# Paged attention: cache blocks fetched page by page into 16 partitions each, and the forget-gate sums of the sample moved out of its stage

## The chip, the cores and the metric

The kernel runs on one core of a Trainium2 chip. The metric is the device time of one execution in microseconds (us). PE is the matrix engine (PEld its weight loads), DVE the vector engine, ACT the scalar engine, POOL GpSimd and SP SyncE, which does no arithmetic here and only issues transfers.

## The reference, cut to what matters

The program is a two-layer language model over a prompt of 1024 tokens and a sample batch of 8 sequences with 8 new tokens each; the sample sequences have 1024 cached tokens in a paged cache (pages of 128 tokens, a page table of 8 pages a sequence). Layer 0 mixes with "fox" attention (8 heads of 64) and an RWKV-7 scan, layer 1 with a gated delta rule; each is followed by a feed-forward net. The change touches fox attention alone:

```python
q = rmsnorm(q, q_gain); k = rmsnorm(k, k_gain)
logf = log_sigmoid(fl + b_f)                   # forget gate of each token and head
F = cumsum(logf)                               # over the keys: cached ones first, then the new ones
s = q @ k.T / 8 + F[query] - F[key]            # causal
o = softmax(s) @ v * sigmoid(og)
# sample: k, v and logf of the past come from cache[page_table[b]]: 8 pages of 128 keys a sequence
```

Outputs are also the normalized keys (`fk`), the values (`fv`) and `logf` (`flf`) of all tokens. The maximum over the keys is subtracted before the exponential, so the sum of a query's own row drops out of the softmax.

## The kernel before

The program is a row of phases, each with its own instruction streams for the five engines, and between two phases all engines meet. Fox attention is three phases of the even layer.

`fox_prep` (lines 1196 to 1384) goes through nine tiles of 128 tokens (the ninth, with 64, is the sample). For each tile: `load` brings queries and keys (`pf`), ACT squares them, DVE sums and means, POOL takes the power -1/2 (`rstd`), DVE scales (`qn`, line 1378) and makes the output keys (`ko`, line 1383), PE transposes `qn`, ACT copies the result to `qk` or, for the sample, to `qTs` and `kTs`. `ko` has two buffers: the product of tile i waits until the store of tile i-2 has landed. SP's queue stands in program order: loads of four tiles, the values `v` and the output gates `sog` (lines 1250 to 1253, 4.3 MB), then for each tile its next load and its store; after the first store come the copy of the values to the output `fv` (line 1259), the `logf` outputs and the prompt's sums `fd` (line 1264). ACT applies the sigmoid to `sog` between the tiles (line 1322).

`fox_prompt` (1388 to 1626) makes four turns of two heads, each turn over eight query tiles from the longest (1024 keys) to the shortest: score (PE), `decay` (DVE: score minus F, and the row's extreme, line 1589), exponential (ACT), transposes of the probabilities in chunks of four key tiles (`turn`, line 1503), copies to SBUF by ACT and DVE, values (PE). A query tile with more than four key tiles has two chunks, and the transposes of the second wait for the copies of the first. F of the turn's two heads stands in one of two buffers, loaded by SP with a broadcast to 128 partitions (`decays_in`, line 1433). SP's queue here: F of turns 0 and 1, three cache blocks for the sample, 64 small loads of cached `logf` pages (line 1450), then F of turns 2 and 3:

```python
            decays_in(0)
            decays_in(1)
            ...
            for j in range(3):
                for g in range(NPG):
                    sp.dma_start(kv[j][:, g, :], pools[j % 2][bass.ds(page_of(j // 2 * NPG + g), 1)]
                                 .rearrange("o p c -> p (o c)")).then_inc(kv_in[j][g // HALF], 16)
            for n in range(NB * NPG):
                sp.dma_start(lp[:, n % NPG, n // NPG * H:(n // NPG + 1) * H],
                             pool_lf[bass.ds(page_of(n), 1)].rearrange("o p h -> p (o h)")).then_inc(l_in, 16)
            decays_in(2)
            decays_in(3)
```

`fox_sample` (1629 to 1920) takes the sequences one after the other. A cache block is the keys (even j) or values (odd j) of one sequence: 2.1 MB, eight pages, each fetched by one transfer of 128 partitions by 2 KB; there are five buffers for blocks (`SLOTS`). SP reads the page number from the table, then issues (`load`, line 1685). PE transposes the keys (`turn_keys`, which waits for each half of a block), scores, DVE's `decay` (line 1897), ACT's exponential, PE's transposes and products with the values, then the gate. The sums F of all 64 sequence-heads are made at the start of this phase: transposes of the `logf` pages, two scans (lines 1880 and 1883), a store to memory by ACT (1837) and eight loads by POOL's queue, which broadcast each row to 8 partitions (`fs_F`, line 1716); the first `decay` waits for all of it through POOL's addition in line 1720.

Of the kernel before, what the change touches and what calls it, by code (L numbers as in the profile page):

```python
# [1195 lines left out]
def fox_prep(nc, C, p, q_gain, k_gain, b_f, qk, sog, qTs, kTs, lfs, fk, fv, flf, v, v_in, fd):  # L1196
# [7 lines left out]
    with Phase(nc, "fxp") as ph:  # L1204
        pf = ph.sb("pf", [P, RING, 2 * FOX_W])
        gains, gcol = ph.sb("gains", [P, DH]), ph.sb("gcol", [P, 2])
        bf = ph.sb("bf", [P, H])
        sq = ph.sb("sq", [P, 2, 2 * H * DH])
# [3 lines left out]
        qn = ph.sb("qn", [P, 2, 2 * H, DH])  # L1212
        ko = ph.sb("ko", [P, 2, H, DH])
        FT = ph.sb("FT", [NT * H, P])
        ps = [ph.ps(f"ps{b}", [P, H, P]) for b in range(2)]
# [3 lines left out]
        (gains_in, gcol_in, fv_out, sog_in, fl_in, zeroed, nabbed, logged, lf_done, before_done, lf_out, summed, F_done,  # L1219
         F_out, squared, meaned, rooted, scaled, ko_done, turned, stored, dve_step, act_step) = (ph.sem(s) for s in (  # L1220
             "gains_in", "gcol_in", "fv_out", "sog_in", "fl_in", "zeroed", "nabbed", "logged", "lf_done", "before_done",
# [8 lines left out]
        def _(sp):  # L1230
# [13 lines left out]
            with nc.allow_non_contiguous_dma(reason="a gain per partition"):  # L1244
# [5 lines left out]
            sp.dma_start(v[:], p[0:SEQ, 2 * FOX_W:3 * FOX_W].rearrange("(t p) c -> p t c", p=P)).then_inc(v_in, 16)  # L1250
            sp.dma_start(sog[:, 0:NT, :], p[0:SEQ, 3 * FOX_W:4 * FOX_W].rearrange("(n p) c -> p n c", p=P))\
                .then_inc(sog_in, 16)
            sp.dma_start(sog[:NS, NT, :], p[SEQ:, 3 * FOX_W:4 * FOX_W]).then_inc(sog_in, 16)
            for i in range(N):
# [3 lines left out]
                if i == 0:  # L1258
                    sp.dma_start(fv, p[:, 2 * FOX_W:3 * FOX_W]).then_inc(fv_out, 16)
# [5 lines left out]
            sp.wait_ge(F_out, 16)  # L1265
            sp.wait_ge(fv_out, 16)
# [4 lines left out]
        @block.gpsimd  # L1271
        def _(pool):
            pool.memset(fl[:], 0.0).then_inc(zeroed, 1)
            pool.memset(before[:, :, 0], 0.0).then_inc(zeroed, 1)
            for i in range(N):
                r = rows_of(i)
                pool.wait_ge(meaned, i + 1)
                pool.tensor_tensor(rstd[:r, i, :], ms[:r, i, :], C["half"][:r, :2 * H], ALU.pow).then_inc(rooted, 1)

        @block.scalar  # L1280
        def _(act):
# [34 lines left out]
            for i in range(N):  # L1316
                store(i)
                if i + RING < N:
                    square(i + RING)
                if i + RING == N:  # L1320
                    act.wait_ge(sog_in, 32)
                    act.activation(sog[:, 0:NT, :], sog[:, 0:NT, :], ACT.Sigmoid)
                    act.activation(sog[:NS, NT, :], sog[:NS, NT, :], ACT.Sigmoid)

        @block.tensor
        def _(pe):
# [15 lines left out]
            for i in range(N):  # L1342
                turn(i)

        @block.vector
        def _(dve):
# [26 lines left out]
            for i in range(N):  # L1373
# [10 lines left out]
                if i + AHEAD < N:  # L1384
                    mean(i + AHEAD)


def fox_prompt(nc, C, v, v_in, qk, sog, mixT, fd, page_table, table, table_in, pool_lf, lp, l_in, pools, kv, kv_in):
# [10 lines left out]
    HALF = NPG // 2  # L1399
    with Phase(nc, "fx") as ph:  # L1400
        mask = ph.sb("mask", [P, P])
        F = ph.sb("F", [P, 2, 2, SEQ])
# [7 lines left out]
        F_in = [ph.sem(f"F_in{b}") for b in range(2)]  # L1410
# [21 lines left out]
        def _(sp):  # L1432
            def decays_in(i):
                if i >= 2:
                    sp.wait_ge(decayed, 2 * NT * (i - 1))
                for q in range(2):
                    sp.dma_start(F[:, i % 2, q, :], fd[2 * i + q].partition_broadcast(P)).then_inc(F_in[i % 2], 16)
            sp.dma_start(table[:], page_table.rearrange("b n -> (b n)").unsqueeze(0)).then_inc(table_in, 16)
            decays_in(0)
            decays_in(1)  # L1440
            sp.wait_ge(table_in, 16)

            def page_of(n):
                return sp.value_load(table[0:1, n:n + 1], min_val=0, max_val=N_POOL - 1)
            for j in range(3):
                for g in range(NPG):
                    sp.dma_start(kv[j][:, g, :], pools[j % 2][bass.ds(page_of(j // 2 * NPG + g), 1)]
# [2892 lines left out]
```

## Time and profile before

| | us |
|---|---|
| median of 3 runs (lowest, highest) | 4276.6 (4276.11, 4279.38) |
| profiled execution, its own time | 4274.75 |
| span of the profiled execution | 4273.0 |
| preparation, prompt, sample (of the span) | 56, 191, 160 |

The three phases are 407 us of the span, about a tenth; the change does not reach the others. All times below are counted from the span's start. A row of a timeline gives the start, the duration, the engine (SPq, ACTq: an issue of a transfer), the line, the tensors and, in brackets, the idle time before it with what ended it. A row of windows gives a stretch, the busy time of PE, PEld, DVE, ACT and POOL in that order (instructions in brackets), the granted share of PE's clock, the share of time in which the 16 DMA engines were busy, and GB/s.

### The profile page before, as it was taken

What the parts mean: (1) busy time and instruction counts of PE and PEld (TensorE: products, weight loads), DVE (VectorE), ACT (ScalarE), POOL (GpSimd) and SP (SyncE); (2) the same over time, 40 slices, a digit from 0 to 9 for tenths busy, and PEclk for the clock granted to TensorE, in tenths of its full rate; (3) what the DMA queues carried; (4) which work ended last, traced back from release to release, by engine and by line L of the source; (5) the groups of instructions that cost most, each with busy time, mean ns of one, the idle gap of its engine ahead of it and who ended that gap; (6) DMA issues with size and microseconds to landing.
All of it is one profiled execution on the core that took longest, in us unless ns stands there. A gap on an engine that the chain in (4) does not pass through costs nothing. (4 is left out here: it accounts for less than half of the span.)

```text
span 4273.0 us, 64986 instructions
## 1 busy us (share of the span) xinstructions
PE 3641.8 (85%) x24116; PEld 3465.6 (81%) x24116; DVE 2250.5 (53%) x4052; ACT 899.2 (21%) x1696; POOL 1264.1 (30%) x1003
## 2 busy tenths in 40 slices
PE   8998588874656979999998899858876799999997
PEld 8998377753434979999997899847776799999996
DVE  3155678634332166656555765147754266565654
ACT  2000233214322021111111222024441111111113
POOL 4221233323120242323231332224433333232321
PEclk9999689966877989999999999968887899999998
DMA  5254211016046121111110222223232111111111
GB/s 180 77 157 149 90 44 44 7 26 212 23 94 216 52 68 35 50 39 49 39 49 14 69 91 71 83 65 84 60 84 65 34 55 49 39 47 41 42 36 51
DMA packets 368619, 297.26 MB, mean 70 GB/s; under 512 B 101808, under 2 KB 327216, under 8 KB 367974
## 3 DMA queue, kind: packets, MB, share of 16 engines
q1 hardware_dynamic: 318888, 235.25, 19.0%
q10 hardware_dynamic: 48412, 57.72, 4.0%
q0 software_dynamic: 1152, 2.12, 0.4%
q8 instruction: 99, 1.62, 0.2%
q14 instruction: 68, 0.55, 0.0%
HBM read 222.70 MB, written 74.29 MB: 70 GB/s over the span
## 5 line engine op out<-in xcount | busy, mean ns | idle before, releaser
L992 PE MATMUL fup_acc<-ffn_high,fup_wh 128*128 128x364 f32 (+1 forms) x2112 | 699.9, 331 | 45.4 <-POOL fup_wl L916 25.6
L993 PE MATMUL fup_acc<-ffn_low,fup_wh 128*128 128x364 f32 (+1 forms) x2112 | 698.7, 331 | 0.0
L994 PE MATMUL fup_acc<-ffn_high,fup_wl 128*128 128x364 f32 (+1 forms) x2112 | 696.2, 330 | 0.0
L992 PEld LDWEIGHTS fup_acc<-ffn_high,fup_wh 128*128 128x128 f32 x2112 | 400.6, 190 | 47.7 <-POOL fup_wl L916 40.1
L1173 DVE TENSOR_TENSOR trunk_xT<-fup_dn,trunk_xT 128x364 f32<-128x364 f32 x528 | 282.6, 535 | 255.6 <-PE fup_dn L1024 255.6
L993 PEld LDWEIGHTS fup_acc<-ffn_low,fup_wh 128*128 128x128 f32 x2112 | 400.7, 190 | 0.0
L994 PEld LDWEIGHTS fup_acc<-ffn_high,fup_wl 128*128 128x128 f32 x2112 | 400.7, 190 | 0.0
L1022 PE MATMUL fup_dn<-fup_gh,fup_dh 128*128 128x364 f32 (+1 forms) x1056 | 346.9, 328 | 0.0
L1023 PE MATMUL fup_dn<-fup_gl,fup_dh 128*128 128x364 f32 (+1 forms) x1056 | 345.9, 328 | 0.0
L1024 PE MATMUL fup_dn<-fup_gh,fup_dl 128*128 128x364 f32 (+1 forms) x1056 | 345.4, 327 | 0.0
L335 PE MATMUL p_acc<-p_wh,even_in_high 128*128 128x296 f32 (+1 forms) x936 | 282.1, 301 | 10.2 <-DVE even_in_low L374 7.5
L336 PE MATMUL p_acc<-p_wl,even_in_high 128*128 128x296 f32 (+1 forms) x936 | 282.3, 302 | 0.0
L337 PE MATMUL p_acc<-p_wh,even_in_low 128*128 128x296 f32 (+1 forms) x936 | 281.2, 300 | 0.0
L1079 ACT ACTIVATE fup_conv<-fup_hp,fup_cur 128x1024 f32<-128x1024 f32 x88 | 109.5, 1244 | 574.3 <-DVE fup_hs L1148 574.3
L1161 DVE SCALAR_TENSOR_TENSOR fup_conv<-fup_hp,fup_cur,fup_conv 128x1024 f32<-128x1024 f32 x176 | 225.3, 1280 | 3.1
L933 POOL COPY fup_cur<-ffn_taps 128x4 f32 (+1 forms) x88 | 16.5, 188 | 711.1 <-DVE fup_conv L1162 711.1
L916 POOL TENSOR_TENSOR fup_wl<-fup_ws,fup_wh 128x1024 fp32r<-128x1024 f32 x88 | 211.3, 2401 | 7.1
L1145 DVE TENSOR_TENSOR fup_hp<-fup_acc,fup_rs 128x364 f32<-128x364 f32 (+1 forms) x264 | 125.4, 505 | 159.7 <-PE fup_acc L994 145.7
L992 PE MATMUL gqkv_acc<-odd_in_high,gqkv_wh 128*128 128x364 f32 (+1 forms) x576 | 191.3, 332 | 20.4 <-DVE odd_in_low L1116 17.9
L1023 PEld LDWEIGHTS fup_dn<-fup_gl,fup_dh 128*128 128x128 f32 x1056 | 198.7, 188 | 0.0
L1022 PEld LDWEIGHTS fup_dn<-fup_gh,fup_dh 128*128 128x128 f32 x1056 | 198.1, 188 | 0.1
L1024 PEld LDWEIGHTS fup_dn<-fup_gh,fup_dl 128*128 128x128 f32 x1056 | 198.0, 187 | 0.0
(718 smaller groups left out, 8109.2 us busy)
## 6 DMA issues: line engine op xcount, KB each, us to landing
fup_ws<-in_ffn_w_up SPq DMA_DIRECT2D x88, 512.0 KB, 4.0
fup_ds<-in_ffn_w_down SPq DMA_DIRECT2D x22, 1024.0 KB, 5.9
ev<-p_o ACTq DMA_DIRECT2D x104, 148.0 KB, 1.8
p_ws<-in_ev_w_in SPq DMA_DIRECT2D x12, 1184.0 KB, 7.1
qkv<-gqkv_conv ACTq DMA_DIRECT2D x24, 544.0 KB, 2.7
gqkv_ws<-in_od_w_in SPq DMA_DIRECT2D x24, 512.0 KB, 4.1
fox_kv<-in_cache_fox_k SPq DMA_DIRECT2D x40, 256.0 KB, 3.0
fox_kv<-in_cache_fox_v SPq DMA_DIRECT2D x40, 256.0 KB, 3.0
```

Of the source, the lines that this page charges most:

```text
L335: pe.matmul(ps, xh[:, k, cols], wh[:, b, k], start=(k == 0), stop=False)
L336: pe.matmul(ps, xh[:, k, cols], wl[:, b, k], start=False, stop=False)
L337: mm = pe.matmul(ps, xl[:, k, cols], wh[:, b, k], start=False, stop=(k == KD - 1))
L916: pool.tensor_tensor(wl[:, b], ws[:, b], wh[:, b], ALU.subtract).then_inc(low, 1)
L992: pe.matmul(ps, wh[:, b, k], xh[:, k, c0:c0 + w_], start=(k == 0), stop=False)
L993: pe.matmul(ps, wh[:, b, k], xl[:, k, c0:c0 + w_], start=False, stop=False)
L994: mm = pe.matmul(ps, wl[:, b, k], xh[:, k, c0:c0 + w_], start=False, stop=(k == KD - 1))
L1022: pe.matmul(ps, dh[:, s, cols], gh[:, s, c0:c0 + w_], start=(s == 0), stop=False)
L1023: pe.matmul(ps, dh[:, s, cols], gl[:, s, c0:c0 + w_], start=False, stop=False)
L1024: mm = pe.matmul(ps, dl[:, s, cols], gh[:, s, c0:c0 + w_], start=False, stop=(s == 1))
L1161: dve.scalar_tensor_tensor(cp, hp[:, b, j:j + SEQ], cur[:, b, j:j + 1], cp, ALU.mult, ALU.add)
L1173: dve.tensor_tensor(xT[:, t, c0:c0 + w_], dn[m % 2][:, :w_], xT[:, t, c0:c0 + w_], ALU.add).then_inc(added, 1)
```

## The change

- A cache block is laid out otherwise: a page goes to 16 partitions (page g to 16g to 16g+15), each of which gets eight consecutive keys, 16 KB in one run. A block is still eight transfers of one page by SP (`load_block`), 256 KB each. Six buffers stand in place of five, and a block has one semaphore in place of two for its halves. The order of the keys inside a block changes, so the sums F are stored in that order.
- The cached `logf` pages come by one indirect transfer that POOL issues in `fox_prep` (64 partitions by 4 KB); their sums are made there: a reduction, three small PE products, eight scans of 128 and a reordering copy on DVE, after the last tile. The sums are stored at the start of `fox_prompt` (nine stores by SP) and loaded in `fox_sample` for each sequence by SP: four transfers of 16 partitions by 4 KB into one of three buffers. The 64 small loads, the eight broadcast loads of POOL and what was computed at the start of `fox_sample` are gone.
- In `fox_prep` the loads of `v` and `sog` move behind the store of tile 5, together with F of turns 0 and 1 of the prompt (2.1 MB as written), and so ahead of the stores of tiles 6 to 8; the sigmoid moves behind the tiles. The copy of the values to `fv` moves to `fox_prompt`, behind three cache blocks.
- In `fox_prompt` PE's scores of tile n+2 are cut into two parts, each issued behind one chunk of `turn(n)`.

```diff
@@ fox_prep @@
+        pages = ph.sb("pages", [NB * NPG, 1], I32)
+        lf2, one_row = room[2][:NB * NPG, 2 * FOX_W:2 * FOX_W + PAGE * H], ph.sb("one_row", [NB * NPG, PAGE])
...
             load(3)
-            sp.dma_start(v[:], p[0:SEQ, 2 * FOX_W:3 * FOX_W].rearrange("(t p) c -> p t c", p=P)).then_inc(v_in, 16)
-            sp.dma_start(sog[:, 0:NT, :], p[0:SEQ, 3 * FOX_W:4 * FOX_W].rearrange("(n p) c -> p n c", p=P))\
-                .then_inc(sog_in, 16)
-            sp.dma_start(sog[:NS, NT, :], p[SEQ:, 3 * FOX_W:4 * FOX_W]).then_inc(sog_in, 16)
+            sp.dma_start(pages[:], page_table.rearrange("b (g o) -> (b g) o", o=1)).then_inc(pages_in, 16)
+            sp.dma_start(table[:], page_table.rearrange("b n -> (b n)").unsqueeze(0)).then_inc(rows_in, 16)
             for i in range(N):
                 if i + RING < N:
                     load(i + RING)
                 store(i)
                 if i == 0:
-                    sp.dma_start(fv, p[:, 2 * FOX_W:3 * FOX_W]).then_inc(fv_out, 16)
...
+                if i + RING == N:
+                    sp.dma_start(v[:], p[0:SEQ, 2 * FOX_W:3 * FOX_W].rearrange("(t p) c -> p t c", p=P))\
+                        .then_inc(v_in, 16)
+                    sp.dma_start(sog[:, 0:NT, :], p[0:SEQ, 3 * FOX_W:4 * FOX_W].rearrange("(n p) c -> p n c", p=P))\
+                        .then_inc(sog_in, 16)
+                    sp.dma_start(sog[:NS, NT, :], p[SEQ:, 3 * FOX_W:4 * FOX_W]).then_inc(sog_in, 16)
+                    sp.wait_ge(F_out, 16)
+                    for t in range(2):
+                        for q in range(2):
+                            sp.dma_start(F[:, t, q, :], fd[2 * t + q].partition_broadcast(P)).then_inc(F_in[t], 16)
...
                 pool.tensor_tensor(rstd[:r, i, :], ms[:r, i, :], C["half"][:r, :2 * H], ALU.pow).then_inc(rooted, 1)
+                if i == 2:
+                    pool.wait_ge(pages_in, 16)
+                    pool.indirect_dma_start(lf2[:], None, pool_lf, bass.IndirectOffsetOnAxis(ap=pages[:, 0:1], axis=0))\
+                        .then_inc(gathered, 16)
...
+            dve.wait_ge(gathered, 16)
+            dve.tensor_reduce(tot[:], lf2.rearrange("p (k h) -> p h k", h=H), AX.X, ALU.add).then_inc(totalled, 1)
+            dve.wait_ge(past_summed, 1)
+            dve.tensor_scalar(Fn[:], psF[:H, P:P + NS], -1.0, None, ALU.mult)
+            dve.tensor_tensor(nex[:], tot[:], psF[:NB * NPG, 0:H], ALU.subtract).then_inc(prior_done, 1)
+            for h in range(H):
+                ins = dve.tensor_tensor_scan(Fc[:, h], one_row[:], lf2.rearrange("p (k h) -> p h k", h=H)[:, h],
+                                             nex[:, h:h + 1], ALU.mult, ALU.subtract)
+            dve.tensor_copy(Fs.rearrange("p h (j s) -> p h s j", s=16), Fc.rearrange("p h (s j) -> p h s j", s=16))
...
@@ fox_prompt @@
-            decays_in(0)
-            decays_in(1)
...
-            for n in range(NB * NPG):
-                sp.dma_start(lp[:, n % NPG, n // NPG * H:(n // NPG + 1) * H],
-                             pool_lf[bass.ds(page_of(n), 1)].rearrange("o p h -> p (o h)")).then_inc(l_in, 16)
-            decays_in(2)
-            decays_in(3)
+            for b in range(NB):
+                sp.dma_start(past[b], Fs[b * NPG:(b + 1) * NPG].rearrange("p h (j s) -> p (h j) s", s=16))\
+                    .then_inc(fs_out, 16)
+            sp.dma_start(new, Fn[:]).then_inc(fs_out, 16)
+            for j in range(3):
+                load_block(sp, j, blocks, table, kv, kv_in)
+            sp.dma_start(fv, p[:, 2 * FOX_W:3 * FOX_W]).then_inc(fv_out, 16)
+            for i in range(2, turns):
+                sp.wait_ge(decayed, 2 * NT * (i - 1))
+                for q in range(2):
+                    sp.dma_start(F[:, i % 2, q, :], fd[2 * i + q].partition_broadcast(P)).then_inc(F_in[i % 2], 16)
...
             for n in range(U):
-                turn(n)
-                if n + 2 < U:
-                    score(n + 2)
+                for c in range(2):
+                    turn(n, c)
+                    if n + 2 < U:
+                        score(n + 2, c)
                 value(n)
                 turn_gate(n)
...
+def load_block(sp, j, blocks, table, kv, kv_in):
+    slot = j % len(kv_in)
+    for g in range(NPG):
+        n = j // 2 * NPG + g
+        page = sp.value_load(table[0:1, n:n + 1], min_val=0, max_val=N_POOL - 1)
+        sp.dma_start(kv[slot][16 * g:16 * g + 16, :], blocks[j % 2][bass.ds(page, 1)].rearrange("o s c -> s (o c)"))\
+            .then_inc(kv_in[slot], 16)
...
@@ fox_sample @@
-    SLOTS = 5
+    SLOTS, FR = 6, 3
...
-            for j in range(3, 2 * NB):
-                load(j)
+            for i in seqs:
+                sp.wait_ge(F_clear, 1 if i == 0 else min(i, FR - 1) + 2)
+                if i >= FR:
+                    sp.wait_ge(maxed, i - FR + 1)
+                for m in range(4):
+                    pair = past[i * H + 2 * m:i * H + 2 * m + 2]
+                    sp.dma_start(F[32 * m:32 * m + MR, i % FR, :PAST], bc(pair, 1, TS)).then_inc(F_in[i % FR], 16)
+                if i == 0:
+                    sp.wait_ge(F_clear, 2)
+                    for m in range(4):
+                        sp.dma_start(FN[32 * m:32 * m + MR], bc(new[2 * m:2 * m + 2], 1, TS)).then_inc(FN_in, 16)
+                for j in (2 * i + 3, 2 * i + 4):
+                    if j < 2 * NB:
+                        load(j)
...
-            pool.wait_ge(F_out, 16)
-            for h in range(H):
-                r = 32 * (h // 2) + TS * (h % 2)
-                pool.dma_start(F[r:r + TS], fds.rearrange("(b h) k -> h b k", h=H)[h].partition_broadcast(TS))\
-                    .then_inc(F_in, 16)
-            pool.wait_ge(F_in, 16 * H)
-            pool.tensor_tensor(F[:, :, PAST:], F[:, :, PAST:], bc(causal[:], 1, NB), ALU.add).then_inc(F_set, 1)
...
-                if m == 0:
-                    landed(pe, 2 * i, c)
+                if u == 0:
+                    landed(pe, 2 * i)
...
+            def bar(i):
+                dve.wait_ge(F_in[i % FR], 64 * (i // FR + 1))
+                dve.tensor_tensor(F[:, i % FR, PAST:], FN[:, i * TS:(i + 1) * TS], causal[:], ALU.add).then_inc(F_set, 1)
```

## Rows read from the trace of the kernel before

**Rows 1.** Windows of the three phases: preparation, prompt, sample.
```profile
973.00:1029.00 56.00, 17.96 (x76) 14.20 (x76) 31.08 (x50) 26.69 (x33) 29.80 (x11) 0.50 0.70 239
1029.00:1220.00 191.00, 133.12 (x1088) 87.36 (x1088) 79.13 (x217) 78.15 (x185) 35.40 (x66) 0.86 0.19 58
1220.00:1380.00 160.00, 95.63 (x1126) 71.25 (x1126) 42.09 (x77) 33.17 (x65) 15.07 (x16) 0.78 0.72 187
```
**Rows 2.** Waits in the prompt: engine, line, released by: us, times, longest.
```profile
DVE fx_sc L1589 <- POOL fx_F L1471: 34.3, 2, 24.8
...
PE fx_psT L1512 <- ACT fx_pT L1559: 15.4, 16, 2.9
```
**Rows 3.** Timeline of SP's issues in the prompt.
```profile
1029.67 1.76 SPq L1437 DMA_DIRECT2D fx_F<-fox_decay  x4
...
1059.73 70.58 SPq L1450 DMA_DIRECT2D fox_lp<-in_cache_fox_logf  x64
1130.35 1.85 SPq L1437 DMA_DIRECT2D fx_F<-fox_decay  x4
```
**Rows 4.** Timeline of DVE, first decay of turn 0 and of turn 2.
```profile
1035.99 1.23 DVE L1589 CUSTOM_DVE_ANT_0 fx_sc<-fx_S,fx_F 128x1024 f32<-128x1024 f32 x1 [9.52 <-POOL fx_F L1471]
...
1136.57 1.23 DVE L1589 CUSTOM_DVE_ANT_0 fx_sc<-fx_S,fx_F 128x1024 f32<-128x1024 f32 x1 [24.76 <-POOL fx_F L1471]
```
**Rows 5.** Windows of the prompt: turn 1 and turn 2.
```profile
1075.60:1113.20 37.60, 29.91 (x272) 20.04 (x270) 19.65 (x54) 19.16 (x46) 7.63 (x14) 1.00 0.07 5
...
1136.60:1177.40 40.80, 34.28 (x268) 22.23 (x270) 19.77 (x54) 19.17 (x46) 8.85 (x17) 0.86 0.03 9
```
**Rows 6.** Timeline of DVE in the preparation: tiles 3, 5 and 8.
```profile
1008.38 0.69 DVE L1383 TENSOR_TENSOR fxp_ko<-fxp_qn,fxp_gains 128x512 f32<-128x512 f32 x1 [6.23 <-DMA out_fk<-fxp_ko]
...
1015.66 0.69 DVE L1383 TENSOR_TENSOR fxp_ko<-fxp_qn,fxp_gains 128x512 f32<-128x512 f32 x1
...
1025.79 0.68 DVE L1383 TENSOR_TENSOR fxp_ko<-fxp_qn,fxp_gains 64x512 f32<-64x512 f32 x1
```
**Rows 7.** Groups of instructions in the preparation: busy us, mean ns, idle before.
```profile
L1278 POOL TENSOR_TENSOR fxp_rstd<-fxp_ms,trunk_half 128x16 f32<-128x16 f32 (+1 forms) x9 | 29.6, 3303 | 20.4 <-DVE fxp_ms L1353 20.4
...
L1352 DVE TENSOR_REDUCE fxp_ss<-fxp_sq 128x16 f32<-128x1024 f32 (+1 forms) x9 | 10.9, 1211 | 14.1 <-ACT fxp_sq L1293 14.1
```
**Rows 8.** DMA issues of the page: count, KB each, median us to landing.
```profile
fox_kv<-in_cache_fox_k SPq DMA_DIRECT2D x40, 256.0 KB, 3.0
```
**Rows 9.** Timeline of DVE at the start of the sample phase: the two scans.
```profile
1227.45 2.27 DVE L1880 TENSOR_TENSOR_SCAN trunk_xT<-fs_sc,fs_PS 64x1024 f32<-64x1024 f32 x1
1229.75 0.22 DVE L1883 TENSOR_TENSOR_SCAN trunk_xT<-fs_sc,trunk_xT,fs_PS 64x8 f32<-64x8 f32 x1
```
**Rows 10.** Waits in the sample phase.
```profile
DVE fs_sc L1897 <- POOL fs_F L1720: 32.7, 1, 32.7
```
**Rows 11.** Timeline of SP's issues in the sample phase.
```profile
1220.56 8.40 SPq L1696 DMA_DIRECT2D fs_kv<-in_cache_fox_v  x8
...
1292.97 8.38 SPq L1696 DMA_DIRECT2D fs_kv<-in_cache_fox_k  x8
1302.14 8.03 SPq L1696 DMA_DIRECT2D fs_kv<-in_cache_fox_v  x8
```
**Rows 12.** Timeline in the sample phase: PE's last keys, DVE's end.
```profile
1353.29 3.87 PE L1732 MATMUL fs_PS<-trunk_ident,fs_kv 128*128 128x128 f32 x16 [4.71 <-DMA fs_kv<-in_cache_fox_k]
...
1379.17 0.42 DVE L1920 TENSOR_TENSOR even_mix_foxT<-fs_PS,fs_sgT 128x256 f32<-128x256 f32 x1 [0.73 <-PE fs_PS L1778]
```
**Rows 13.** Windows: loads to 64 partitions; `fs_F` beside a block; loads to 128 partitions.
```profile
885.50:889.50 4.00, 0.00 (x0) 0.00 (x0) 0.00 (x0) 0.00 (x0) 3.71 (x5) 0.50 1.00 224
1240.00:1264.00 24.00, 0.00 (x0) 0.00 (x0) 0.00 (x0) 0.00 (x0) 0.00 (x0) 0.50 1.06 146
...
1380.80:1392.00 11.20, 0.00 (x0) 0.00 (x0) 8.52 (x6) 7.85 (x6) 0.00 (x0) 0.50 1.02 407
```
**Rows 14.** DMA queues, 1240 to 1264 us (q0 is POOL's): packets, MB, share.
```profile
q0 software_dynamic: 987, 1.74, 56.3%
```

More of the change, by code:

```diff
@@ L1319, in _ @@
                     square(i + RING)
[L1320 to L1323, printed above, removed]
+            act.wait_ge(sog_in, 32)
+            act.activation(sog[:, 0:NT, :], sog[:, 0:NT, :], ACT.Sigmoid)
+            act.activation(sog[:NS, NT, :], sog[:NS, NT, :], ACT.Sigmoid)
         @block.tensor
@@ L1409, in fox_prompt @@
         psO, psG = ph.ps("psO", [P, 512]), ph.ps("psG", [P, 512])
-        F_in = [ph.sem(f"F_in{b}") for b in range(2)]
+        fv_out, fs_out = ph.sem("fv_out"), ph.sem("fs_out")
         (masked, barred, scored, decayed, expd, turned, copied_a, copied_b, valued, inverted, gated, gate_turned, o_copied,
@@ L1487, in _, with score @@
             pe.wait_ge(v_in, 16)
-            def score(n):
+            def score(n, c):
                 i, qt = n // NT, tile_of(n)
                 L = length(n)
-                if n:
+                if n and c == 0:
                     pe.wait_ge(decayed, 2 * n)
-                for c0 in range(0, L, 512):
+                for c0 in range(512 * c, min(L, 512 * c + 512), 512):
                     w = min(512, L - c0)
@@ L1501, in score, with turn @@
                             ins.then_inc(scored, 1)
-            def turn(n):
+            def turn(n, c):
                 qt = tile_of(n)
-                for c in range(chunks(n)):
+                if c < chunks(n):
                     for q in range(2):
@@ L1536, in turn_gate @@
                              C["ident"][:]).then_inc(gate_turned, 1)
-            score(0)
-            score(1)
+            for n in range(2):
+                for c in range(2):
+                    score(n, c)
             for n in range(U):
-                turn(n)
-                if n + 2 < U:
-                    score(n + 2)
+                for c in range(2):
+                    turn(n, c)
+                    if n + 2 < U:
+                        score(n + 2, c)
                 value(n)
@@ L1639, in fox_sample @@
     HALF = NPG // 2
-    SLOTS = 5
+    SLOTS, FR = 6, 3
     with Phase(nc, "fs") as ph:
-        kv = kv + [ph.sb(f"kv{b}", [P, NPG, FOX_W]) for b in (3, 4)]
+        kv = kv + [ph.sb(f"kv{b}", [P, NPG * FOX_W]) for b in range(3, SLOTS)]
         kT = spare[:, 0:4096].rearrange("p (u x) -> p u x", u=8)
@@ L1674, in keys, with landed @@
         def keys(i):
-            return kv[2 * i % SLOTS]
+            return kv[2 * i % SLOTS].rearrange("p (j c) -> p j c", c=FOX_W)
         def values_of(i):
-            return kv[(2 * i + 1) % SLOTS]
-        def landed(eng, j, half):
-            eng.wait_ge(kv_in[j % SLOTS][half], 16 * HALF * (j // SLOTS + 1))
+            return kv[(2 * i + 1) % SLOTS].rearrange("p (j c) -> p j c", c=FOX_W)
+        def landed(eng, j):
+            eng.wait_ge(kv_in[j % SLOTS], 16 * NPG * (j // SLOTS + 1))
         @block.sync
         def _(sp):
+            past, new = fds
             def load(j):
@@ L1692, in load @@
                         sp.wait_ge(k_turned, 8 * (i + 1))
[L1693 to L1699 removed]
+                load_block(sp, j, blocks, table, kv, kv_in)
+            for i in seqs:
[12 more added lines that the diff above has]
+                        load(j)
         @block.gpsimd
@@ L1703, in _ @@
             step = Chain(pool, consts)
-            step(pool.memset(vn[:], 0.0))
-            step(pool.memset(ones_row[:], 1.0))
+            pool.memset(F[:, 0], 0.0).then_inc(F_clear, 1)
+            pool.memset(FN[:], 0.0).then_inc(F_clear, 1)
+            for b in range(1, FR):
+                pool.memset(F[:, b], 0.0).then_inc(F_clear, 1)
             step(pool.memset(low[:], 1.0))
@@ L1763, in values @@
                 pe.wait_ge(p_copied, i + 1)
-                for half in range(2):
-                    landed(pe, 2 * i + 1, half)
+                landed(pe, 2 * i + 1)
                 pe.wait_ge(vn_in[i % 2], 16 * (i // 2 + 1))
@@ L1908, in _ @@
                     copy_keys(dve, dve.tensor_copy, i + 1, 5)
+                    bar(i + 1)
                 dve.wait_ge(inverted, i + 1)
```

138 lines of the change are left out of this document (62 added, 76 removed).

## The prediction

> **What bounds the kernel now.** I read the windows of the three phases first, because a mean over the span says nothing of 407 us in 4273 [rows 1]: in the preparation the transfers are busy (0.70) and no engine is, in the prompt it is the other way round (PE 133 us of 191, DMA 0.19), in the sample phase both are high (DMA 0.72). Then the waits of each phase, for what ends last there. In the prompt two groups matter [rows 2]: DVE's first subtraction of a turn waits for F, 34.3 us in two waits, the longer 24.8; and PE waits 16 times, 15.4 us in sum, for ACT's copies between the two chunks of a tile. The issues of SP explain the first: F of turns 2 and 3 stands behind 64 small loads that take 70.58 us to issue and comes out at 1130.35 [rows 3], so turn 2 begins at 1136.57 after 24.76 us of nothing [rows 4]. The clock falls in that gap: turn 1 ran at the granted 1.00 (the 2.4 GHz level) in 37.6 us, turn 2 at a mean of 0.86 in 40.8 [rows 5]. In the sample phase one wait of 32.7 us, again for F, stands at the head [rows 10]; behind it SP's blocks set the pace (8.4 us to issue eight pages [rows 11]), and PE waits 4.71 us for a half of the last keys [rows 12]. In the preparation the product of tile 3 waits 6.23 us for an output store [rows 6], which is queued behind 4.3 MB of `v`, `sog` and then `fv`.
>
> **Preparation.** With `v` and `sog` behind the store of tile 5, the 6.2 us go. POOL's indirect issue stands between two powers; the trace has no such issue here, so I bound it by nothing and by one power, 3.3 us [rows 7], and take 1 because POOL has slack between tiles (idle 20.4 us in the same row). The product of tile 5 then ends at 1015.66 + 0.69 - 6.2 + 1 = 1011.2. Behind its store SP issues `v`, `sog` and F of two turns, 6.4 MB, and only then the stores of tiles 6 to 8. At the 407 GB/s of loads to 128 partitions [rows 13] that is 15.8 us, and with 3.0 us to land [rows 8] the store of tile 6 is done at 1030.0. The product of tile 8 waits for it and ends at 1030.7 in place of 1026.5. Behind it come, all new on the path: the reduction 1.2 (as a reduction of the same size [rows 7]), about 1.5 for PE's products and two small DVE instructions (an estimate from the shortest forms, 0.4 to 0.7 [rows 6, 12]), eight scans of 128, and a reordering copy of 1024 columns, 1.2 [rows 4]. A scan costs (2.27 - 0.22) / 1016 = 2.0 ns a column beyond 0.22 [rows 9], so 0.46 each, 3.7 together. The sum is 7.6: DVE ends at 1038.3. ACT's late sigmoid runs beside that. With 1.5 for the meeting of the engines the prompt starts at 1039.8, 10.1 later than 1029.67 [rows 3]. But F is there already: the first subtraction came 6.3 us after the start [rows 3, 4], now after some 3 for the scores. It starts **7 us later** (bounds: 3 earlier, if the stores slip past the loads on free engines and the scans are short; 12 later).
>
> **Prompt.** F of turns 2 and 3 now waits for `decayed` of the turn before last, and stands behind nine stores of sums, three blocks and the copy `fv`. Those are 24 pages and some 10 issues: at 1.28 us a page (below) about 31 us plus 10 for the rest, so F of turn 2 is free to go when turn 0 ends, some 38 us into the phase, and lands about 25 us ahead of need. That cover is gone only near 2.5 us a page. So of the 24.76 us, **23.4** go (1.4 stay, as between other turns), and turn 2 keeps the clock: 40.8 to 37.6, **3.2** [rows 5]. Cutting the scores fills a part of the 15.4 us of PE's waits [rows 2]: a wait is 0.96 us, and a tile's score part is of that size, but DVE and ACT each hold near half of a turn [rows 5], and what PE gains at one place it may lose at the next. I take half, **8** (bounds 0 and 15). At the start of the sample phase the sum is 7 - 23.4 - 3.2 - 8 = -27.6.
>
> **Sample.** The 32.7 us go in their old form: sums are made, and F of sequence 0 takes 4 + 4 issues by SP, 3.5 us at some 0.44 (1.76 for four [rows 3]). With the wait gone the stage is paced by the blocks. Three of 16 are there at the start; the last keys are block 14, the 96th page from there. PE needs the whole block (the halves had their own semaphores), and from PE's last keys to the end there are 1379.6 - 1353.3 = 26.3 us [rows 12]. So the stage is 3.5 + 96c + 3.0 + 26.3 = 32.8 + 96c, with c the us per page; before it was 1379.6 - 1220.56 = 159.0 [rows 11, 12]. All hangs on c, and no row shows a transfer to 16 partitions in 16 KB runs. From below: SP's issue, 9.17 us between two blocks' first issues [rows 11], or 1.15 a page, and with the four F issues of a sequence (4 x 0.44 over 16 pages) 0.11 more: 1.26. A load to 64 partitions ran at 224 GB/s [rows 13], which is 1.17 a page. From above: `fs_F`, loads to eight partitions in 4 KB runs beside a block, 1.74 MB in 56.3% of 24 us on 16 engines [rows 14], 8.05 GB/s an engine; at that rate a page takes 2.04. I take 1.28, near the 64-partition row: eight pages in the queue go to eight different groups of partitions, and a row of the eight-partition kind fights a second queue. F itself, 0.26 MB a sequence, adds 0.04 (at 407 GB/s) to 0.13 (as eight partitions), I take 0.1: **c = 1.38**, the stage 165.3, **6.3 longer**.
>
> The Trainium skill speaks against the change: "SBUF — State Buffer", section "Door 1: The DMA port swizzle (why `[64,N]` ≈ `[32,N]`)", has a transfer's rate follow the ports that its partitions reach, 16 partitions 4 ports of 16, measured at 104 GB/s, and its section "Can I just issue two DMAs to hit both halves?" says that two transfers to different halves run one after the other. By it a page is an estimated 2.52 us, c 2.62 and the time about 4374. The fall from 407 to 224 GB/s at 64 partitions [rows 13] agrees with the first section; no row here shows the second.
>
> **Sum.** -27.6 + 6.3 = -21.3 from the profiled execution's 4274.75 gives 4253.5; the median stands 1.85 above that execution, so about **4255**. The stage breaks even with the gain at 96c = 159.0 + 27.6 - 32.8, c = 1.60. About 0.2% (8.6 us) is what a measurement of this kernel can tell from no change: faster by more needs c under 1.51, slower by more c over 1.69.
>
> **Rivals.** (a) *Issue-bound*: the queued pages overlap fully, SP alone sets the pace, c = 1.26: 32.8 + 121.0 = 153.8, 5.2 shorter, 4244. For it: SP was the pace before, and the runs are eight times longer. Against: fewer partitions at a time halved the rate once [rows 13]. (b) *Pages partly in step*, c from 1.6 to 2.0: 4276 to 4315. For it: the eight-partition row. (c) The other side, *pages in step*: each of 16 engines writes into the same 16 partitions, then all go on to the next page, so that only one page's partitions are served at a time. It decides from c = 1.69 on; with the page at 2.04 of [rows 14], c = 2.14, the stage is 238.2 (79 longer), and the time 4328. For it: the halving at 64 partitions, which stays although the loads there are queued too [rows 13]; against: `fs_F` kept 8.05 GB/s an engine at half the partitions and against a second queue, so 16 should do better. The two sections of the Trainium skill named above describe this mechanism, with a price higher still. (d) *The waits move*: the gains in the prompt are eaten by a preparation 12 us longer and PE's scores gaining 0: -27.6 becomes -14.6, and with c = 1.38 the time is 4268; this lies within the forecast's own range.
>
> **How the numbers follow.** The forecast, c from 1.26 to 1.6 with the bounds of the preparation and the scores, has 0.50 and its own range of 4244 to 4276; (a) 0.13, (b) 0.15, (c) 0.22; (d) is some 0.1 of the forecast's 0.50. Faster: (a), and four fifths of the forecast, 0.53. Same: a tenth of the forecast and a third of (b), 0.10. Slower: the rest, 0.37. The range runs from 4235, (a) with the scores' better bound in part, to 4328, (c) at its lower price; beyond it lies the half of (c) with a higher price, and little on the other side.
>
> **What would show it.** Right: no wait of DVE for F at turn 2 and equal turns of about 37.6 us at clock 1.00; DVE's last work of the preparation near 1038; the first subtraction of the prompt near 1043; pages landing 1.3 to 1.4 us apart in the sample phase, with PE's waits there for `fs_kv`; the stage near 165. Wrong: landings over 1.7 us apart (c), SP's issues back to back with no DMA wait (a), turn 2 still waiting for F because the three blocks or `fv` hold the queue, or scans far from 0.46.

## The result and the profile after

The changed kernel takes 4359.8 us (median of four runs, 4347.6 to 4380.1) against 4276.4 (four runs, 4270.6 to 4279.4): a ratio of 1.0202, 95% interval 1.0158 to 1.0245. It is slower, by 1.6 to 2.4%, and outside the range of 4235 to 4328. The profiled execution took 4352.8 (span 4350.9).

The windows of the phases, preparation, prompt, sample, and a stretch inside the sample phase (columns as in [rows 1]):

```profile
973.00:1042.00 69.00, 18.84 (x82) 14.78 (x82) 37.26 (x62) 27.47 (x33) 31.25 (x13) 0.50 0.63 197
1042.00:1196.50 154.50, 124.61 (x1093) 83.03 (x1094) 79.22 (x219) 79.25 (x185) 36.09 (x67) 0.97 0.43 72
1196.50:1468.00 271.50, 96.75 (x1112) 69.39 (x1111) 40.23 (x81) 32.93 (x65) 3.16 (x8) 0.66 0.79 109
1205.00:1290.00 85.00, 22.61 (x286) 15.55 (x284) 8.78 (x17) 8.11 (x16) 0.00 (x0) 0.64 1.02 127
```

The preparation is 13 us longer, the prompt 36 shorter at a granted clock of 0.97, and the sample phase has grown from 160 to 271. In its last row the 16 engines are never idle (1.02) and move 127 GB/s, where the loads to 128 partitions of [rows 13] moved 407 at the same share. One page of 256 KB at 127 GB/s is 2.06 us; the median of its 16 KB packets is 2.07.

DVE's timeline of the preparation and the prompt (to be set beside [rows 4, 6]):

```profile
1034.11 0.68 DVE L1404 TENSOR_TENSOR fox_kv<-fox_kv,fxp_gains 64x512 f32<-64x512 f32 x1 [12.06 <-DMA out_fk<-fox_kv]
1034.72 1.97 DVE L1408 TENSOR_REDUCE fxp_tot<-fox_kv 64x8 f32<-64x1024 f32 x1
...
1038.06 3.11 DVE L1415 TENSOR_TENSOR_SCAN fox_kv<-fxp_one_row,fxp_nex,fox_kv 64x128 f32<-64x128 f32 x8
1041.20 1.04 DVE L1419 COPY fox_p_Fs<-fox_kv 64x1024 f32<-64x1024 f32 x1
1046.05 1.23 DVE L1617 CUSTOM_DVE_ANT_0 fx_sc<-fx_S,fox_p_F 128x1024 f32<-128x1024 f32 x1 [3.81 <-PE fx_S L1524]
...
1119.57 1.22 DVE L1617 CUSTOM_DVE_ANT_0 fx_sc<-fx_S,fox_p_F 128x1024 f32<-128x1024 f32 x1 [1.62 <-PE fx_S L1524]
```

Tile 8 waits 12.06 us for an output store behind 6.4 MB; the sums take 7.4 us on the path; turn 2 waits 1.62 for its scores, and 24.76 for F no longer. In the sample phase the waits name F once more, though it is another F than in [rows 10]:

```profile
ACT trunk_xT L1851 <- PE fs_PS L1769: 227.1, 31, 45.2
DVE fs_F L1916 <- DMA fs_F<-fox_decay_s: 172.2, 6, 44.0
```

The sums of a sequence are issued behind the blocks, and DVE asks for them six times too early. A reader who stops here blames the sums. The issues of SP say why they are late:

```profile
1233.17 7.79 SPq L1663 DMA_DIRECT2D fox_kv<-in_cache_fox_k  x8
1241.01 2.58 SPq L1737 DMA_DIRECT2D fs_F<-fox_decay_s  x4
1244.99 18.86 SPq L1663 DMA_DIRECT2D fox_kv<-in_cache_fox_v  x8
...
1348.04 16.39 SPq L1663 DMA_DIRECT2D fox_kv<-in_cache_fox_k  x8
1364.54 7.05 SPq L1737 DMA_DIRECT2D fs_F<-fox_decay_s  x4
```

Eight pages that took 7.79 us to issue take 16.39 later on, which is 2.05 a page: from then on SP issues as fast as pages leave. The end of the phase, DVE:

```profile
1341.02 0.17 DVE L1916 TENSOR_TENSOR fs_F<-fs_FN,fs_causal 128x8 f32<-128x8 f32 x1 [24.55 <-DMA fs_F<-fox_decay_s]
...
1379.11 0.17 DVE L1916 TENSOR_TENSOR fs_F<-fs_FN,fs_causal 128x8 f32<-128x8 f32 x1 [27.46 <-DMA fs_F<-fox_decay_s]
...
1417.88 0.17 DVE L1916 TENSOR_TENSOR fs_F<-fs_FN,fs_causal 128x8 f32<-128x8 f32 x1 [27.66 <-DMA fs_F<-fox_decay_s]
...
1441.21 0.17 DVE L1916 TENSOR_TENSOR fs_F<-fs_FN,fs_causal 128x8 f32<-128x8 f32 x1 [12.23 <-DMA fs_F<-fox_decay_s]
...
1466.80 0.42 DVE L1948 TENSOR_TENSOR even_mix_foxT<-fs_PS,fs_sgT 128x256 f32<-128x256 f32 x1 [0.50 <-PE fs_PS L1814]
```

A sequence takes 38.1 and 38.8 us, 33.1 of them for its 16 pages.

Where the 78.0 us between the two profiled executions lie, by DVE: the first subtraction of the prompt comes 10.1 later (1046.05 against 1035.99), DVE's first instruction of the sample phase 24.6 earlier (1195.41 against 1219.96), and the phase from there to DVE's last instruction has 271.8 us in place of 159.6, 112.2 more. That makes 87.6. The other -9.7 lie behind the phase, where nothing was changed: from there to the span's end it is 2893.4 before, 2883.7 after, and 2880 to 2894 in the kernels below. That spread stays unexplained. There is one ahead of the preparation too: its first issue, ACT's load of `fxp_bf`, stands at 973.52 before, at 974.03 after, and at 970.5 to 976.2 in the kernels below, though nothing ahead of it differs. So the preparations of two kernels are compared from that issue: the first subtraction comes 62.5 us behind it before and 72.0 after.

### The profile page after: what moved, and what is told of

It is laid out like the page before. It is cut to its first block and busy times, and to the rows that moved or that the text cites. A ratio compares the mean times of both kernels' runs of the same rounds, so it can differ in the third digit from the quotient of the medians.

```text
span 4350.9 us, 64655 instructions
## 1 busy us (share of the span) xinstructions
PE 3636.1 (84%) x24112; PEld 3461.6 (80%) x24112; DVE 2256.2 (52%) x4069; ACT 900.6 (21%) x1696; POOL 1246.5 (29%) x997
## 3 DMA queue, kind: packets, MB, share of 16 engines
q8 instruction: 99, 1.62, 0.2%
```

## The experiments

All kernels below are the changed one with the edit shown, unless another base is named. "Stage" is DVE's first to last instruction of the sample phase; the rate is that of 1205 to 1290 us; the packet is the median of the pages' packets there. A time given without a range is of one execution, and the four of the changed kernel spread over 32 us, so a difference of 10 us between two such times shows nothing; the readings rest on the stages and packets. In e2, e3 and e6 the sums keep their old order, so keys meet the sums of other keys: the transfers and the work are the same, the values are not.

| kernel | a page's partitions | packet us | GB/s | stage us | time us |
|---|---|---|---|---|---|
| before | 128 | | | 159.6 | 4276 |
| changed | 16 neighbours | 16 KB: 2.07 | 127 | 271.8 | 4360 |
| e1_pages128 | 128 | 2 KB: 0.08 | 210 (from 1215) | 165.8 | 4250 |
| e2_stride8 | 16, each 8th | 16 KB: 0.98 | 188 | 188.0 | 4275 |
| e3_part32 | 32 neighbours | 8 KB: 0.61 | 200 | 192.6 | 4277 |
| e4_sums_ahead | 16 neighbours | 16 KB: 1.99 | | 271.0 | 4363 |
| e5_halves | 16 neighbours | 16 KB: 2.04 | 127 | 278.5 | 4357 |
| e6_before16 (base: before) | 16 neighbours | 16 KB: 2.15 | | 255.8 | 4370 |
| e10_two_queues | 16 neighbours | 16 KB: 2.06 (SP), 2.09 (POOL) | 125 | 287.8 | 4371 |

**The old layout of the pages alone.** e1_pages128 (cut; the stores of the sums follow the same order):

```diff
-            dve.tensor_copy(Fs.rearrange("p h (j s) -> p h s j", s=16), Fc.rearrange("p h (s j) -> p h s j", s=16))
+            dve.tensor_copy(Fs[:], Fc)
...
-        sp.dma_start(kv[slot][16 * g:16 * g + 16, :], blocks[j % 2][bass.ds(page, 1)].rearrange("o s c -> s (o c)"))\
+        sp.dma_start(kv[slot][:, g * FOX_W:(g + 1) * FOX_W],
+                     blocks[j % 2][bass.ds(page, 1)].rearrange("o s (j c) -> (o s j) c", c=FOX_W))\
```

> The changed kernel, but each page goes to 128 partitions in runs of 2 KB as before, with the sums stored in the order that this needs. Theory P (where a page lands sets its rate: 16 neighbouring partitions take 2.07 us a page): a page is paced by SP's issue again, some 1.15 us, the sample stage falls from 271 to 150-175 us and the time to 4240-4265, below the kernel before. Rival F (the sums queued behind the blocks cost the stage, whatever the pages do): DVE still waits over 100 us for the sums in the stage, and the time stays above 4300.

4250.0 (five runs, 4246.2 to 4254.7), ratio 0.9941, interval 0.9916 to 0.9965: faster than before, by 0.6%. The stage falls from 271.8 to 165.8, so 106.0 of the 112.2 us by which the sample phase had grown hang on where a page lands. (In the old order of the sums SP's eight stores take 2.77 us in place of 6.64; they lie in the prompt, not in the stage.) The stretch from 1215 to 1290 us:

```profile
1215.00:1290.00 75.00, 34.59 (x419) 24.62 (x417) 13.61 (x27) 12.52 (x25) 0.00 (x0) 0.76 0.69 210
```

The engines are busy 0.69 of the time; SP's issue is the pace again. The rival is half right: DVE still waits 67.8 us for the sums, which stand behind the blocks, but that costs little where blocks are fast.

**Partitions or runs?** e2_stride8 keeps packets, source and issues and moves the rows apart; e3_part32 halves the runs:

```diff
-        sp.dma_start(kv[slot][16 * g:16 * g + 16, :], ...
+        sp.dma_start(kv[slot][g:P:NPG, :], ...                                                  # e2_stride8
+        sp.dma_start(kv[slot][32 * (g % 4):32 * (g % 4) + 32, 2048 * (g // 4):2048 * (g // 4) + 2048], ...  # e3_part32
```

> The changed kernel, but page g goes to the partitions g, g+8, ..., g+120 in place of 16 neighbours; runs of 16 KB, source and issues stay (the sums keep their old order, so the scores mix keys and sums of different keys). Theory P (the neighbouring partitions of a page share a way into the memory): the 16 KB packet falls from 2.07 us to 1.0-1.3 and the time to 4260-4300. Rival S (a run of 16 KB is slow in itself, at the source or as a packet): the packet stays at 2.0-2.1 us and the time at 4345-4380.

> The changed kernel, but a page goes to 32 neighbouring partitions in runs of 8 KB (the sums keep their old order). Theory P: twice the partitions, half the time: a page at 1.0-1.3 us (two packets of 0.5-0.65 us on each of 16 engines), the time at 4260-4300. Rival S (what costs is the contiguous source of a page, the same here): a page stays at 2.0-2.1 us, the time above 4340.

The 16 KB packet falls from 2.07 to 0.98 us when its 16 partitions lie eight apart. So neither the run of 16 KB nor its source is slow; 16 neighbours are. With 32 neighbours a page is two packets of 0.61 on each engine, 1.23. The windows from 1205 to 1290 us, of e2_stride8 first, then of e3_part32:

```profile
1205.00:1290.00 85.00, 40.32 (x463) 27.91 (x461) 16.95 (x34) 14.46 (x28) 0.00 (x0) 0.76 0.71 188
```

```profile
1205.00:1290.00 85.00, 33.60 (x423) 24.22 (x415) 12.84 (x26) 12.16 (x24) 0.00 (x0) 0.74 0.93 200
```

The first is no longer held by the engines (share 0.71) but by SP, whose issue of a block takes 9.3 to 10.1 us in this form; the second still is (0.93).

**In step, or beside each other?** e5_halves changes only the order of the pages, e10_two_queues gives half of them to POOL's queue:

```diff
-    for g in range(NPG):
+    for g in (0, 4, 1, 5, 2, 6, 3, 7):                        # e5_halves
...
+            for j in range(3, 2 * NB):                        # e10_two_queues: POOL, pages 4 to 7
+                load_half(pool, j, range(4, 8))
```

> The changed kernel, but SP issues the pages of a block in the order 0, 4, 1, 5, 2, 6, 3, 7, so that two pages that follow each other go to different halves of the 128 partitions. Theory P in step (all 16 engines work on one page, then all on the next): the order changes nothing, packets stay at 2.0-2.15 us, the time at 4340-4380. Rival P overlapping (queued pages run beside each other where their partitions don't share a way in): packets fall towards 1.0-1.3 us and the time towards 4280.

> The changed kernel, but in the sample stage POOL issues pages 4 to 7 of each block in its own queue (partitions 64 to 127), SP pages 0 to 3 (partitions 0 to 63). Theory P in step (one engine works off both queues in turn, and each packet waits for its 4 neighbours): the moved bytes stay at 125-135 GB/s, the time above 4335. Rival (two queues keep two groups of partitions busy at once): 180-250 GB/s in the stage, the time at 4270-4310.

Neither order nor queue changes the rate. e5_halves, then e10_two_queues, 1205 to 1290 us:

```profile
1205.00:1290.00 85.00, 22.61 (x289) 15.81 (x288) 8.79 (x17) 8.71 (x17) 0.00 (x0) 0.68 1.02 127
```

```profile
1205.00:1290.00 85.00, 14.12 (x153) 10.21 (x151) 4.78 (x9) 4.75 (x9) 10.75 (x23) 0.58 1.02 125
```

Pages that wait in the queue do not run beside the one in work, even when they go to the other half of the memory, from one queue or from two. The packets of e10 show the turns: eleven of SP's queue begin between 1263.22 and 1263.38 us and eleven of POOL's between 1265.24 and 1265.39, so most of the 16 engines go from one page to the next together, which is what "in step" means here. Which engine a packet ran on the trace does not say.

**The layout alone, in the kernel before.** e6_before16 (cut; the three blocks of the prompt are changed likewise, and PE waits for a whole block):

```diff
-                    sp.dma_start(kv[j % SLOTS][:, g, :], pools[j % 2][bass.ds(page, 1)].rearrange("o p c -> p (o c)"))\
+                    sp.dma_start(kv[j % SLOTS][16 * g:16 * g + 16].rearrange("p g c -> p (g c)"),
+                                 pools[j % 2][bass.ds(page, 1)].rearrange("o (s j) c -> (o s) (j c)", j=NPG))\
```

> The kernel before with one thing changed: each page of a cache block goes to 16 neighbouring partitions in runs of 16 KB, and PE waits for a whole block (the sums keep their old order, so keys and sums of different keys meet). Theory P (the layout alone costs the time): pages at 2.0-2.1 us, the last keys land some 215 us after the start of the stage or later, the stage grows by 60-100 us, and as the 64 small loads and F of turn 2 stand behind 24 slow pages in the prompt, that may grow by up to 25: 4335-4400. Rival (only together with the other edits, as the sums that share SP's queue): under 4310.

4370.3, 94 more than before, with none of the other edits of the change; the stage is 255.8 against 159.6. The waits of its sample phase:

```profile
DVE fs_sc L1900 <- POOL fs_F L1722: 61.0, 1, 61.0
```

The one wait for the sums is 61.0 where [rows 10] had 32.7: POOL's loads share the engines with the slow pages.

**The sums' place.** e4_sums_ahead issues the sums of sequence i+1 ahead of blocks 2i+3 and 2i+4:

```diff
+            sums(0)
             for i in seqs:
...
+                if i + 1 < NB:
+                    sums(i + 1)
                 for j in (2 * i + 3, 2 * i + 4):
```

> The changed kernel, but SP issues the sums of a sequence one sequence earlier, ahead of two blocks. Theory F (the sums stand behind 16 slow pages, and DVE's wait for them keeps SP from issuing further blocks): the first wait of 44 us goes, later ones shrink, the stage falls by 25-40 us to 230-245, the time to 4310-4330, with pages still at 2.07 us. Rival (the pages alone pace the stage, and DVE would wait for keys in place of sums): the stage stays within 10 us of 271, the time at 4340-4380.

The rival holds: stage 271.0, time 4363.4. The wait mostly changed its name, from DVE's for the sums to PE's for keys (e4_sums_ahead, sample phase):

```profile
PE fs_PS L1773 <- DMA fox_kv<-in_cache_fox_k: 90.0, 4, 27.7
...
PE fs_PS L1773 <- DMA fs_kv<-in_cache_fox_k: 52.2, 2, 29.6
DVE fs_F L1920 <- DMA fs_F<-fox_decay_s: 16.0, 3, 8.9
```

**The missing 5 us of a sequence.** A sequence took 38.1 and 38.8 us, its 16 pages 33.1. Between two sequences the trace of the changed kernel has a hole (window of 1331 to 1333 us):

```profile
1331.00:1333.00 2.00, 0.00 (x0) 0.00 (x0) 0.00 (x0) 0.00 (x0) 0.00 (x0) 0.50 0.13 51
```

A share of 0.13 is two engines of 16: they carry the sums while the others are idle. Three kernels moved the sums, with pages of 16 neighbours kept:

```diff
# e11_act_sums16: four transfers of two rows, ACT's queue (sequences 2 to 7)
+                    for m in range(4):
+                        pair = fds[0][(i + 2) * H + 2 * m:(i + 2) * H + 2 * m + 2]
+                        act.dma_start(F[32 * m:32 * m + MR, (i + 2) % FR, :PAST], bc(pair, 1, TS))\
...
# e12_sums_rows: eight transfers of one row, SP's queue (e13_act_rows: the same in ACT's queue)
+                for h in range(H):
+                    r = 32 * (h // 2) + TS * (h % 2)
+                    sp.dma_start(F[r:r + TS, i % FR, :PAST], past[i * H + h].partition_broadcast(TS))\
...
```

> The changed kernel with its pages of 16 partitions, but the sums of sequences 2 to 7 issued by ACT in its own queue. In the changed kernel a sequence takes 38.1 to 38.8 us though 16 pages of 2.07 us are 33.1. Theory G (the missing 5 to 6 us are the sums: their packets run on two engines at a time and SP's pages behind them come late): a sequence falls to 33-34.5 us, the stage from 272 to 232-248, the time to 4315-4335. Rival (the missing time is the pages' own, as waits for free slots or for the issue): a sequence stays at 37.5-39 us, the time above 4345.

> The changed kernel with its pages of 16 partitions; the sums of a sequence come by eight transfers of one row to 8 partitions in place of four of two rows to 16, still by SP. Theory H (a transfer of two rows runs on two engines, the others stand idle meanwhile, and a sequence loses 5 us): more engines take part, the hole in the transfers between two sequences falls to 1-3 us, a sequence from 38.5 to 34-36 us, the stage from 272 to 240-258, the time to 4320-4340. Rival (the hole comes from the number of transfers in the queue or from SP's issue, which doubles here for the sums): a sequence at 38-42 us, the time at 4350-4385.

> As e11_act_sums16 (sums of sequences 2 to 7 in ACT's queue), with eight transfers of one row to 8 partitions. Theory H: spread over more engines, the sums need not wait behind some 30 pages' packets on two engines, they land in time, a sequence falls from the 49 us of e11 to 33-35, the stage to 230-245, the time to 4310-4330. Rival (a second queue beside in-step pages is late whatever its shape): a sequence stays over 38 us, the time above 4340.

e11: 4352.6, stage 259.5. The engines stay busy, but one or two packets of the sums go between two of a page on the two engines that have both, so the sums of sequences 2 to 4 come 49 us apart and DVE waits 104.1 us for them. e12: 4363.1, stage 266.3; the hole is filled, yet a sequence is 38.2 to 40.7 us. The sums' 4 KB packets now take about 0.5 us, where in the changed kernel they take 0.16 in the hole and 0.5 to 0.6 beside pages, which may be why. Theory H fails there. e13: 4343.7, stage 254.2; PE waits for keys again, and five sequences from DVE's subtraction at 1263.80 to that at 1440.98 average 35.4. All three gained less than their theories said: e12 lies where its rival had it, e11 by its time alone (its sequences are longer than either said), and e13 between the two. The windows of 1250 to 1400 us, of e11, e12 and e13:

```profile
1250.00:1400.00 150.00, 47.83 (x538) 35.27 (x538) 15.85 (x31) 16.22 (x32) 0.00 (x0) 0.63 0.96 140
```

```profile
1250.00:1400.00 150.00, 51.14 (x556) 36.51 (x556) 18.15 (x36) 16.22 (x32) 0.00 (x0) 0.65 1.03 124
```

```profile
1250.00:1400.00 150.00, 49.88 (x567) 37.82 (x568) 18.85 (x37) 16.83 (x33) 0.00 (x0) 0.64 1.02 130
```

In all three the engines carry 124 to 140 GB/s, whoever issues the sums. How the 5 us divide between the two engines and the sums' own few partitions stays open.

**Two steps towards a better kernel.** e7_prep_order is e1_pages128 with the loads one tile later, e8_act_sums adds the sums in ACT's queue (the edit of e11):

```diff
-                if i + RING == N:
+                if i == N - 3:
                     sp.dma_start(v[:], ...
...
```

> The changed kernel with pages of 128 partitions (as in e1_pages128), and v, sog and F of two turns behind the store of tile 6 in place of tile 5. Theory Q (the product of tile 8 waits 12 us for the store of tile 6, which is queued behind 6.4 MB): that wait goes, DVE's tail ends some 11 us earlier; the preparation then ends with the last stores and the sigmoid, 4-8 us earlier, the time 4240-4246 against 4250 of e1_pages128. Rival (the end of the preparation is set by the landing of v and sog or by the stores, now later): no gain or a loss of up to 4 us.

> As e7_prep_order, and the sums of sequences 2 to 7 are issued by ACT in its own queue in place of SP. Theory I (with pages of 128 partitions SP's issue sets the pace of the stage, 3.9 us of each sequence's 21 for the sums): a sequence falls to 17-18 us, the stage by 20-27 us, the time to 4215-4228. Rival (another thing paces it, as PE and the copies of keys, or ACT's extra issues): the stage stays within 8 us of 163, the time above 4235.

e7: 4244.6 (4242.6 to 4256.8), ratio 0.9938, 0.9915 to 0.996. Tile 8's wait of 11.8 us is gone and DVE is done at 1030.3. From ACT's first issue of the phase to the first subtraction, in e1 and then in e7:

```profile
971.42 0.35 ACTq L1300 DMA_DIRECT2D fxp_bf<-in_fox_b_f  x1
...
1043.21 1.23 DVE L1617 CUSTOM_DVE_ANT_0 fx_sc<-fx_S,fox_p_F 128x1024 f32<-128x1024 f32 x1 [4.19 <-PE fx_S L1524]
```

```profile
974.77 0.35 ACTq L1300 DMA_DIRECT2D fxp_bf<-in_fox_b_f  x1
...
1042.30 1.23 DVE L1617 CUSTOM_DVE_ANT_0 fx_sc<-fx_S,fox_p_F 128x1024 f32<-128x1024 f32 x1 [11.97 <-PE fx_S L1524]
```

That is 71.8 us in e1 and 67.5 in e7 (67.7 in e8 and 68.0 in e9, which have the same preparation): the step is worth 4.3, the lower end of the 4 to 8 expected. Counted from the span's start it would seem to be 1, as this execution came to the phase 3.4 us later. It is not the 12 of tile 8's wait, since now the landing of `sog` sets the end, as the rival had it: ACT starts its sigmoid at 1032.01, after a wait of 6.16 for `sog`, and SP stores the sums only at 1038.36. The executions of e7 overlap with those of e1 (4246.2 to 4254.7), so the times alone do not part the two.

e8: 4222.8 (4219.9 to 4230.1), ratio 0.9882, 0.9863 to 0.9901, the fastest here. SP's issues of e8, one sequence:

```profile
1217.82 8.33 SPq L1663 DMA_DIRECT2D fs_kv<-in_cache_fox_v  x8
1226.92 7.96 SPq L1663 DMA_DIRECT2D fox_kv<-in_cache_fox_k  x8
1235.65 8.43 SPq L1663 DMA_DIRECT2D fox_kv<-in_cache_fox_v  x8
```

A sequence is 17.8 us, against 21.1 in e1, and the stage 144.1.

**The cut scores.** e9_scores_whole is e8_act_sums with both parts of the scores behind both chunks:

```diff
                 for c in range(2):
                     turn(n, c)
+                for c in range(2):
                     if n + 2 < U:
```

> As e8_act_sums, but in the prompt both parts of a tile's scores stand behind both chunks of turn, as before the change. Theory C (the cut scores fill PE's waits for the copies between the chunks): a turn of the prompt grows from 36.7 us by 1 to 3, PE's waits for ACT's copies from 3.5 us to some 15, and the phase by 4 to 11. Rival (the cut gives nothing, the shorter turns of the changed kernel come from the clock or from what no longer runs beside them): turns stay within 0.3 us of 36.7.

4233.1. PE's waits for ACT's copies in the prompt, of e8 (with the cut), then of e9:

```profile
PE fx_psT L1538 <- ACT fx_pT L1587: 3.5, 4, 1.0
```

```profile
PE fx_psT L1538 <- ACT fx_pT L1588: 15.5, 16, 2.9
```

The cut takes 12.0 us off these waits, while others grow (PE's for DVE's copies, 8.6 in place of 2.8). Turns 0 to 2 take 38.9, 39.5 and 38.9 us against 36.2, 36.7 and 37.8, and from the first subtraction to the sample phase it is 159.1 against 151.2: 7.9 us for the cut, by one execution of each. Part of it may be the clock's: the mean granted share is 0.95 in e9 and 0.96 in e8, and PE is busy for 127.0 us against 123.3 with the same 1080 matmuls. At a granted 1.00 in both, turn 1 took 37.6 us in the kernel before [rows 5], and in the changed kernel 36.8:

```profile
1082.80:1119.60 36.80, 30.17 (x278) 20.32 (x276) 19.50 (x55) 19.46 (x46) 8.69 (x16) 1.00 0.81 172
```

## Why the prediction was wrong, step by step

- **The page (the failing step).** "I take 1.28, near the 64-partition row: eight pages in the queue go to eight different groups of partitions". They do not help each other: e5 and e10 show it. A page took 2.06, and the row that I put at the upper bound, `fs_F` with 8.05 GB/s an engine and so 2.04 a page [rows 14], had the right number. It was set aside for its second queue and its fewer partitions, both guesses; whether those 8 partitions were slow for the same reason no run shows, so the agreement may be chance. The rival (c), at 0.22, named the mechanism.
- **c and the stage.** Block 14 landed by some 1435 (the sums queued behind it start there), so the 96 pages took (1435 - 1203.3) / 96 = 2.41 each in place of 1.38: 2.06 for the page and 0.35 that I put down to the sums that share its queue, which I had at 0.1. That is most of why 4360 lies above the 4328 of (c). The end of the sum came out by luck, 26.0 us from the last wait (1441.2) against 26.3: I had PE wait for the last keys there, and it was DVE that waited for the sums of sequence 6, which stand behind block 14, with the work of sequences 6 and 7 still to come. The 3.5 at the start were 6.6 (1203.28 - 1196.71), as four issues took 2.6 us, not 1.8.
- **Ports.** The Trainium skill, "SBUF — State Buffer", section "Door 1: The DMA port swizzle (why `[64,N]` ≈ `[32,N]`)", names the mechanism: partitions share ports, 16 neighbours reach 4 of 16. The traces agree in kind and order: 127 GB/s for 16 neighbours and about 200 for 32. The 127 lies above the 104 GB/s that the Trainium skill has in that section for a single transfer of 1 MiB, and above the 109 or so that it has there as the limit of 4 ports; the measurement decides. By the formula of the Trainium skill there, 16 partitions eight apart reach 8 ports, which is an estimate, and there the packet halved to 0.98 us. The Trainium skill's section "Can I just issue two DMAs to hit both halves?" on the same page, by which two transfers to different halves run one after the other, is borne out by e5 and e10. The estimate of about 4374 from the Trainium skill's figure was nearer than mine.
- **Preparation.** Predicted 7 later (bounds -3 and 12), measured 10.1, of which 0.5 lie ahead of the phase. Tile 8 ended at 1034.8, not 1030.7; 1.4 of that is tile 5, later than forecast, most of the rest the 6.4 MB, as the engines moved 365 GB/s from 1013.5 to 1031 us and not 407. The tail was 7.4 against 7.6: the reduction 1.97 (1.2), the scans 3.11 (3.7).
- **Prompt.** Right in the wait for F, which is gone, and in turn 2, which holds the clock; F's cover held in spite of 2.06 us a page. From the first subtraction to the sample phase the sum was -34.6, as predicted, but that it fits so closely is luck. The four turns without the gap took 160.6 us before and 149.4 after, 11.2 less where I had 3.2 for the clock and 8 for the cut. Turn 1, at a granted 1.00 both times, gave 0.8 of that and turn 2 gave 4.1; turns 0 and 3, which I had not given a gain of the clock, went from 0.88 and 0.91 to 0.95 and 1.00 and gave 2.8 and 3.5. How the 11.2 divide between the cut and the clock is not shown; the 7.9 of e9 hold both.
- **What the change was worth without its layout**: -27.6 predicted by the start of the sample phase, -24.6 measured, and e1 at 4250. That e1's stage of 165.8 is near the forecast's 165.3 is chance: the forecast's 1.38 a page was meant for 16 partitions, and e1 has 128.

## What to carry to other kernels

Before runs are made longer, look at which partitions one transfer touches: here transfers to 16 neighbours moved 125 to 127 GB/s together, with others queued behind them, in both orders and with one queue as with two. When a wait names a small transfer, ask what stands ahead of it in the same queue; while those transfers set the pace, moving the small one (e4) only renames the wait. And where a row of the trace already bounds the unknown cost, an argument for overlap needs a row of its own before the better value is taken.

## What the runs showed of the hardware

- 16 KB to one partition is not slow in itself: 0.98 us with the 16 rows eight partitions apart, 2.07 as neighbours, from the same source with the same issues.
- A strided set of partitions costs SP more to issue: 9.3 to 10.1 us for eight pages against 7.8.
- A transfer of two rows, each broadcast to 8 partitions, kept two of 16 engines busy (share 0.13); with eight transfers of one row (e12) there were at most eight packets of the sums at a time, but for 0.7 us.
- Where pages leave more slowly than SP issues them, the issue itself stretches: 16.39 us for eight pages that took 7.79.
